# Three convolution groups tap by tap on VectorE, merged diagonal score steps, last block in halves

## What was changed

The first token tile's channel groups 0 to 2 are no longer convolved by TensorE. VectorE does them with one instruction per tap, 31 for each group, multiplying a shifted view of `upad` by a per-channel weight and adding to a float32 sum; their shifted copies are no longer made (13 sets of 16 transfers are left of 16), and a small load of `tap_w` is new. In VectorE's order 93 taps (K) stand between the evictions of the projections and in the first two attention tiles. The last diagonal key block (128 columns) is put in one step with the second (384 columns): one pair of banks, one exp of 2x512, so that 144 steps are left of 160. Of the last output block, the first 512 columns are finished first, and its residual sum and squares are taken in halves; the block before it is finished by VectorE in place of ScalarE and GpSimd. The order strings and the bank and slot strings are new throughout.

```diff
-STEPS = [(h, t, j) for h, t in TILES for j in range(4 * t + 4)]
+def key_blocks(h, t):
+    whole = [(h, t, ((j, 0),)) for j in range(4 * t + 1)]
+    return whole + [(h, t, ((4 * t + 1, 0), (4 * t + 3, 384))), (h, t, ((4 * t + 2, 0),))]
+
+STEPS = [s for tile in TILES for s in key_blocks(*tile)]
...
+TAPPED = [(0, cc) for cc in range(3)]
+TAPS = [(*p, k) for pair in (TAPPED[:2], TAPPED[2:]) for k in range(CONV_K) for p in pair]
...
     "dve": (
-        "0Xvvqgvvuvq1q2u3v46quv5guvuuuuuu7u8uuuuuygqyyyrlodsmrlgfoFTdsmCfqCFCMrqCloTdVsmfFqrlyTodgsAmAUqfUyFATUgyrAlodsmfFryoldgTsmfqFCMCrCClgTodVUsm"
...
+        "0Xvvqgvkuqvv2q13uv46ugvqu5vuKKu7KKKKuKKuKKKKKu8uKKuKKKuKKKKKKKuKKuKKKKuKKKKuKKKKKKgKKKqKKKKKKKKKKKKKKKKKKKKKKKKKKKKyKrloKKdKKsmrlgfoFTdKKsmK"
+        "KKKKKKKKKKKKCMfqFCCqrloTdVsmqfFrylToCdAgsmUqAfyUAFTgAUyrlodsmfFryoldgTsmfCFCMqrCogClTdVsUmqfFrlqodyTsgmqAAUfUyAAFTUgyroldsmfrlyoUgFdTCsmCqM"
...
+    tap_sum = [A.alloc_at("taps", [128, 512], F32, epi_off + 2048 * n) for n in range(2)] + [ycf[0][:, cc, :] for cc in (2, 3)]
...
             for i in steps:
...
+                for j, at in parts:
+                    c0 = 128 * max(0, j - 4 * t)
+                    for c, bank in enumerate(plan.bank["scores", i]):
+                        pr = slice(c * 64, (c + 1) * 64)
+                        ins = e.matmul(ps[bank][:, at:at + 512 - c0], kT[hs][pr, j * 128:(j + 1) * 128], qT[hs][pr, t * 512 + c0:(t + 1) * 512],
+                                       start=near(t, parts[0][0]) is None, stop=True, skip_group_check=True)
...
+            elif kind == "tap":
+                t, cc, k = a
+                acc = tap_sum[cc] if cc > 1 else tap_sum[cc][:, :]
+                u = upad[:, cc, t * 512 + k:t * 512 + k + 512]
+                w = tapw[:, cc, k:k + 1]
...
+                if k == 0:
...
+                    e.tensor_scalar(out=acc, in0=u, scalar1=w, scalar2=convb[:, cc:cc + 1], op0=ALU.mult, op1=ALU.add).then_inc(signals["tap"], 1)
+                else:
+                    q.wait_ge("tap", no["tap", t, cc, k - 1])
+                    e.scalar_tensor_tensor(out=acc if k < CONV_K - 1 else ycf[t % 2][:, cc, :], in0=u, scalar=w, in1=acc,
+                                           op0=ALU.mult, op1=ALU.add).then_inc(signals["tap"], 1)
...
-            for c0, c1 in ((0, KC - 1), (KC - 1, KC)):
+            for c0, c1 in ((0, KC - 1), (KC - 1, KC)) if k < NTB - 1 else ((0, KC),):
...
+                    if k == NTB - 1 and hf == 0:
+                        ins.then_inc(signals["out_half"], 1)
...
+            elif kind == "resid0":
...
+                q.wait_ge("out_half", 1)
+                e.scalar_tensor_tensor(out=hres[sl][:, 0:512], in0=xres[k % NXR][:, 0:512], scalar=ALPHA, in1=ps[plan.bank["out", k][0]][:, :],
+                                       op0=ALU.mult, op1=ALU.add, accum_out=halves[:, 0:1]).then_inc(signals["resid0"], 1)
...
-                by = ("added" if k == NTB - 2 else "ends", k, i)
+                    by = ("ends", k, i)
```

More of the change, by code:

```diff
@@ L69 @@
 TILES = [(h, t) for h in range(4) for t in TORDER]
-STEPS = [(h, t, j) for h, t in TILES for j in range(4 * t + 4)]
+def key_blocks(h, t):
+    whole = [(h, t, ((j, 0),)) for j in range(4 * t + 1)]
+    return whole + [(h, t, ((4 * t + 1, 0), (4 * t + 3, 384))), (h, t, ((4 * t + 2, 0),))]
+STEPS = [s for tile in TILES for s in key_blocks(*tile)]
+LAST = {(h, t): n for n, (h, t, _) in enumerate(STEPS)}
 ACC = (0, 1, 2)
@@ L87 @@
-        "mmoommmmmoo"),
+        "iiiiiiiiiiiiiiiiiiiiivvvvkgqiiiiiiiiiiiiiiiivviiibqikvavbvkvqbaigRvvavvkqbavvbbbaabaaabbabbaabbaababassspgpspsqssspsppkppsskpppsspspkpsspCps"
+        "sgssppssppssppsptspppkssMpsqssppqssptpsVppssqpsppssCssppstpppsgpspsqsspCsppksstpppsgppssCspksspkpssCppssgpspptpsskssMpsppqppssgpspsptpssVpsp"
+        "qpssqppssCspstpsgppspsqpppssCsskpstppgpsspCsspkspkpssCppssgppsspptpskssMppsqpsspgsppspptsspVsqppssqpssCspptsppgssppscsppsppsCsscpssptpspgssp"
+        "pCsspcpsppcpsspCssgppstpscpppssMscpsspgppstspVpcpccccccctcctmmmmmmmmmoommommommmmomommoommmmmmoommmommommmmoommmmmoo"),
@@ L110, in acc_place @@
+TH_SLOTS = "0020233102120110002230023100210323100232303013022302130231023120"
+GATE_SLOTS = "0123203121021023"
 def acc_place(c, rr):
@@ L127, in pieces @@
     tc = [(t, cc) for t in range(4) for cc in range(4)]
+    convs = [x for x in tc if x not in TAPPED]
     gates = {"pe": [tc[i] for i in (0, 1, 2, 3, 4, 5, 8, 9, 6, 10, 11, 7, 12, 13, 14, 15)],
@@ L137, in pieces @@
           "q": unit("q", q), "k": unit("k", k), "g": unit("ga", ga), "v": unit("v", range(NTB)), "b": unit("b", mt), "a": unit("a", mt),
-          "c": unit("gc", gates["pe"]), "C": each("conv", tc), "M": each("mean", range(4)), "V": each("var", range(4)), "R": [("rows",)],
+          "c": unit("gc", gates["pe"]), "C": each("conv", convs), "M": each("mean", range(4)), "V": each("var", range(4)), "R": [("rows",)],
           "s": each("scores", range(len(STEPS))), "p": each("pv", range(len(STEPS))), "t": each("tr", TILES), "m": each("mg", merge_units()),
@@ L144, in pieces @@
            "L": each("lnv", range(4)), "R": each("rstd", range(4)), "G": each("sig", [(*u, p) for u in merge_units() for p in range(2)]),
-           "Q": each("sqr", range(NTB)), "N": each("nrm", blocks), "Z": [("scaled", a, 0), ("scaled", a, 1)]}
+           "Q": each("sqr", range(NTB)), "N": each("nrm", blocks), "h": [("sqr0", b)]}
     dve = {"X": [("castx",)], "0": [("setup",)], "1": [("eyes2",)], "2": [("lhsg",)], "3": [("gfar",)], "4": [("grow",)], "5": [("bt8",)], "6": [("lamq",)],
            "7": [("neglam",)], "8": [("late",)], "v": each("v_dve", V_DVE), "q": each("q", q), "g": each("sga", ga), "u": each("u", mt),
-           "c": each("gcv", gates["dve"]), "y": each("y", tc), "M": each("msq", range(4)), "V": each("var_sb", range(4)), "C": each("cen", tc),
+           "c": each("gcv", gates["dve"]), "y": each("y", convs), "K": each("tap", TAPS), "k": [("tapw",)], "M": each("msq", range(4)), "V": each("var_sb", range(4)), "C": each("cen", tc),
            "A": each("aff", tc), "U": each("uc", tc), "r": each("rs", TILES), "l": each("rl", TILES), "o": each("o1", TILES),
@@ L152, in pieces @@
            "i": each("st1", range(NTB)), "j": each("st2", range(NTB)), "h": each("sh", blocks), "G": each("gain_dve", range(8)),
-           "H": each("gain2", (12, 13)), "D": each("add_dve", range(8)), "n": [("neg", a), ("neg", b)],
-           "z": [("cent", a, 0), ("cent", a, 1), ("cent", b, 0), ("cent", b, 1)], "E": [("ends", b, 0), ("ends", b, 1)]}
+           "H": each("gain2", (12, 13)), "D": each("add_dve", (*range(8), 12, 13)), "n": [("neg", a), ("neg", b)],
+           "z": [("cent", a, 0), ("cent", a, 1), ("cent", b, 0), ("cent", b, 1)], "E": [("ends", a, 0), ("ends", a, 1), ("ends", b, 0), ("ends", b, 1)], "P": [("resid0", b)]}
     loads = [x for k in range(1, 4) for x in (("x0", k), ("wv", k), ("wh0", k))] + [("x1", k) for k in range(4)]
@@ L159, in pieces @@
             "S": each("scl", tc), "c": each("gcm", tc), "m": each("mt", merge_units()), "r": each("rp2", range(NTB)),
-            "G": each("gain_pool", range(8, 12)), "D": each("add_pool", range(8, 14)), "Z": [("added", a, 0), ("added", a, 1)]}
-    sp = {"f": each("first", ("x", "wv", "wh")), "1": [("small",)], "2": [("gscr",)], "u": each("u4", tc), "n": [("ln",)], "x": each("ldx", range(NTB)),
+            "G": each("gain_pool", range(8, 12)), "D": each("add_pool", range(8, 12))}
+    sp = {"f": each("first", ("x", "wv", "wh")), "1": [("small",)], "2": [("gscr",)], "w": [("tapw_in",)], "u": each("u4", convs), "n": [("ln",)], "x": each("ldx", range(NTB)),
           "s": each("st", [(k, 0) for k in blocks] + [(a, 0), (a, 1), (b, 0), (b, 1)])}
@@ L225, in banks @@
             self.bank[item] = banks[0] if len(banks) == 1 else tuple(banks)
-            begins = kind not in ("init", "pv") and item not in self.begun or kind == "init" and a[1] == 0 or kind == "pv" and STEPS[a[0]][2] == 0
+            begins = kind not in ("init", "pv") and item not in self.begun or kind == "init" and a[1] == 0 or kind == "pv" and STEPS[a[0]][2][0][0] == 0
             self.emptied[item] = [by.get(b) for b in banks] if begins else []
             if kind == "pv":
-                h, t, j = STEPS[a[0]]
-                if j == 4 * t + 3:
+                h, t, _ = STEPS[a[0]]
+                if a[0] == LAST[h, t]:
                     by.update({bank: ("osb", h, t, i) for i, bank in enumerate(ACC)})
@@ L360, in build @@
     convw_d = dt_in("conv_w", [128, 16, NQ])
+    tapw_d = dt_in("tap_w", [128, 4, CONV_K])
     convb_d = dt_in("conv_b", [128, 4])
@@ L391, in build @@
     eye32 = A.alloc("eye32", [128, 32], F32)
+    tapw = A.alloc("tapw", [128, 4, CONV_K], F32)
     convb = A.alloc("convb", [128, 4], F32)
@@ L467, in build @@
     nmr = [A.alloc("nmr", [128, 2], F32) for _ in range(NSL)]
+    halves = A.alloc("halves", [128, 3], F32)
     assert A.p <= epi_off
@@ L485, in th_of, with y_done @@
```

(138 more changed lines are left out.)

71 lines of the change are left out of this document (31 added, 40 removed).

## What the kernel has to compute

```python
proj = h @ w_in                                  # x is (8, 2048, 1024); one element per core
q, k, v, g_attn, glu, g_conv, gates = split(proj)
# branch A: 4 heads, two score maps per head, q and k 64 wide, v 128 wide
s = q k^T * 64**-0.5 + t5_bias(distance), causal
p = softmax(s)[0] - lam * softmax(s)[1]
y_attn = (rms_norm(p @ v) * (1 - lambda_init) * silu(g_attn)) @ w_attn_proj
# branch B: 512 channels
u = a * sigmoid(b)                               # glu split in a, b
y[t] = sum_{j<31} u[t - 30 + j] * conv_w[j] + conv_b     # causal, depthwise
y_conv = (silu(layer_norm(y)) * silu(g_conv)) @ w_conv_proj + b_conv_proj
# merge
out = (sigmoid(gate_attn) * y_attn + sigmoid(gate_conv) * y_conv) @ w_out
h = layer_norm(ALPHA * h + out)
```

## Baseline

| what | value |
|---|---|
| time, median of 3 | 630.32 us |
| profiled execution: its own time | 630.66 us |
| profiled execution: span of the slowest core (core 6) | 629.0 us |
| spans of the 8 cores | 623.8 to 629.0 us |
| PE busy | 586.7 us, 93% |
| VectorE (DVE) busy | 290.3 us, 46% |
| ScalarE (ACT) busy | 304.0 us, 48% |
| GpSimd (POOL) busy | 210.2 us, 33% |
| granted TensorE clock, core 6 | 0.992 |

### Its profile

One profiled execution on the slowest core, in us unless ns is written; L12 is line 12 of the kernel. 1 busy time (PEld: TensorE's weight loads), 2 busy tenths in 40 slices (PEclk: granted clock), 3 DMA queues, 4 the chain that ended last, 5 costly groups with the idle time before them and its releaser, 6 DMA issues.

```text
span 629.0 us, 12214 instructions; the slowest of 8 cores (623.8 to 629.0 us)
## 1 busy us (share of the span) xinstructions
PE 586.7 (93%) x4221; PEld 309.3 (49%) x4282; DVE 290.3 (46%) x525; ACT 304.0 (48%) x464; POOL 210.2 (33%) x211
## 2 busy tenths in 40 slices
PE   3998999999999999999999988799999999999993
PEld 1443444455555465555554553344444444477781
DVE  1123215213655456645655468732225346365476
ACT  2111111368797878777977663322123315424342
POOL 7000000003252315322533647364212222235974
PEclk9999999999999999999999999999999999999997
DMA  9996171012301112221011644529400033033432
GB/s 169 165 153 118 34 139 31 14 51 54 79 18 45 48 38 31 75 55 36 6 41 28 101 81 123 101 34 202 100 33 35 1 113 123 0 135 135 140 129 102
DMA packets 28192, 48.98 MB, mean 78 GB/s; under 512 B 6079, under 2 KB 19428, under 8 KB 27748
## 3 DMA queue, kind: packets, MB, share of 16 engines
q0 software_dynamic: 8592, 19.20, 19.4%
q1 hardware_dynamic: 19540, 28.98, 15.1%
HBM read 50.13 MB, written 8.39 MB: 93 GB/s over the span
## 4 chain that ended last, share of the span: by engine, by line
PE 73%; DMA 9%; issue 5%; DVE 4%; ACT 4%; POOL 4%; SPq 1%; POOLq 0%; DVEq 0%; ACTq 0%
PE pd L528 43%; PE pd L641 9%; PE pd L692 9%; PE pd L621 5%; DMA xT<-xt 5%; PE pd L583 4%; DMA bcp<-b_conv_proj 2%; PE pd L611 2%; DMA wout<-w_out 2%; DVE upad L975 1%; ACT th L736 1%; POOL xT L1116 1%; ACT pT L766 1%; ACT osb L774 1%; PE pd L649 1%
## 5 line engine op out<-in xcount | busy, mean ns | idle before, releaser
L766 ACT ACTIVATE pT<-pd 128x1024 bf16<-128x1024 f32 (+3 forms) x160 | 138.4, 900 | 38.1 <-PE pd L621 33.1
L528 PE MATMUL pd<-xT,wg 128*128 128x512 bf16 (+1 forms) x629 | 116.6, 336 | 2.4 <-DVE th L849 1.9
L813 ACT ACTIVATE sg<-pd 128x512 f32<-128x512 f32 (+1 forms) x80 | 39.1, 509 | 100.5 <-PE pd L528 76.8
L528 PEld LDWEIGHTS pd<-xT,wg 128*128 128x128 bf16 x640 | 62.4, 98 | 51.4 <-issue 3.0
L1207 POOL TENSOR_TENSOR mergedT<-sg,sg 128x512 bf16<-128x512 f32 (+1 forms) x40 | 46.9, 1175 | 104.5 <-DVE sg L1040 52.0
L641 PE MATMUL pd<-vaug,pT 128*128 128x130 bf16 x1088 | 80.2, 221 | 1.6 <-ACT osb L774 1.3
L528 PE MATMUL pd<-xT,wh 128*128 128x512 bf16 x310 | 74.1, 379 | 4.8 <-DVE oaT L1028 1.9
L641 PEld LDWEIGHTS pd<-vaug,pT 128*128 128x128 bf16 x1088 | 64.6, 98 | 27.8 <-issue 20.2
L736 ACT ACTIVATE th<-pd 128x512 f32<-128x512 f32 x48 | 28.4, 600 | 65.3 <-PE pd L528 51.7
L692 PE MATMUL pd<-wout,mergedT 128*128 128x512 bf16 x249 | 56.2, 379 | 0.6 <-DMA wout<-w_out 0.2
L528 PE MATMUL pd<-xT,wab 128*128 128x512 bf16 x251 | 56.1, 379 | 0.3
(11 more groups left out here) (124 smaller groups left out, 723.2 us busy)
## 6 DMA issues: line engine op xcount, KB each, us to landing
xres<-x SPq DMA_DIRECT2D x16, 512.0 KB, 5.8
y<-hres SPq DMA_DIRECT2D x14, 512.0 KB, 3.0
u<-upad SPq DMA_DIRECT2D x192, 33.8 KB, 1.9
wg<-w_gate POOLq DMA_DIRECT2D x8, 512.0 KB, 6.4
wh<-w_head POOLq DMA_DIRECT2D x3, 768.0 KB, 7.8
u<-upad SPq DMA_DIRECT2D x64, 33.7 KB, 1.9
wab<-w_ab POOLq DMA_DIRECT2D x4, 512.0 KB, 17.4
xT<-xt POOLq DMA_DIRECT2D x2, 1024.0 KB, 32.8
```

Source lines behind the costliest of these rows:

```text
L528: ins = e.matmul(out, left(c), right(c), start=(c == 0), stop=(c == n - 1))
L766: e.activation(out=pT[i % 4][:, :, 0:ncol], in_=src[:, :, 0:ncol], func=AF.Exp, scale=SCALE).then_inc(signals["exp"], 1)
L813: e.activation(out=sg[p][plan.sg[ti, lo, m]][:, 0:w], in_=ps[plan.bank["mg", ti, lo, m][p]][:, 0:w], func=AF.Sigmoid).then_inc(signals["si ...
```

## A guess before measuring

The prediction took TensorE to bound the kernel from 80 to 140 us, busy 59.4 of 60.0 us. It summed 630.3 - 5.7 - 1.5 - 1.0 + 2.0 = 624.1, rounded to 624 us, with a range of 620.5 to 629.

## On the chip

Slower: a run takes 1.7% more time than it did.

| | before | after |
|---|---|---|
| time, median | 631.07 us | 641.9 us (641.27 to 642.8) |
| ratio to the kernel before | | 1.0173 (1.0154 to 1.0191) |
| profiled execution: its own time | 630.66 us | 641.36 us |
| span of the slowest core | 629.0 us | 639.5 us (core 3) |
| VectorE busy | 290.3 us | 352.4 us |

The kernel became 10.8 us slower. The last row of the table says where the time went: attention began 2.2 us earlier and ended 12.1 us later. From there to the end both kernels need nearly the same (629.0 - 374.4 = 254.6 us before, 639.5 - 386.5 = 253.0 us after).

The account below looks back on a forecast made before the run.

Parts of the forecast that it names:

- I put down 2 us: First layer norm's chain and evictions TensorE waits for come late by one or two taps; several banks hide most: 2 us lost.
- strongest way to the other side: Start of attention: VectorE's in-order taps hold TensorE, 10 us against 8.2 gained, about 632 us; chance of slower 0.08.
- The price of a tap: 93 taps on VectorE at 0.686 us each, as an operation of the same form and width: 64 us.
- The convolutions: TensorE's sixteen convolutions cost 30.6 us, 1.91 us each; three fewer give 5.7 us.
- Merging: Score matmuls: no columns taken away, only 16 changes of step with their waits, 0.1 us each: 1.5 us gained.
- tail: Kernel's end: last power no longer waits for GpSimd's addition, half of residual and squares done early: 1.0 us gained.

## Review

### Why the prediction was wrong

The prediction forecast 624 us, 6 us faster; the kernel took 641.9 us, 10.8 us slower.

**The main cause.** VectorE had no room for the third of the three groups. It was busy 88.5 of the 96 us from 80 to 176 us, doing 93 taps beside its evictions and the first attention tiles' normalisation. The last tap, on which the mean of the first layer norm (four matmuls of TensorE) waits, ended at 175.9 us; TensorE had reached the mean at 164.7 us and stood idle for 12.75 us, and its next matmuls ran at half the clock. With the last 14 taps left out the kernel took 629.35 us, and with the third group back on TensorE 628.4 us. Where the mean stands in TensorE's order matters little: with the mean moved behind other work, and the evictions that this work needs put among the last taps, its wait fell by 7.0 us to 5.7, but some 4.0 us of this went into other waits, most of them for VectorE, and the kernel still took 641.7 us.

**The step that failed: "I put down 2 us" for what the taps give back.** The prediction had set 64 us of taps against 43.8 us of idle VectorE, and trusted that several PSUM banks hide most of the lateness that the 20 us over would cause. With six taps left the kernel took 625.5 us, so the other 87 cost 16.4 us in place of 2. What fitted the idle time cost little (with two groups, 62 taps, the kernel took 628.4 us, and some 1.2 us of that are the taps' share). The banks did not hide the last tap, whose result TensorE needed at a set point of its order, and the 20 us over ended in that one wait. Its strongest way to the other side, half of the 20 us on TensorE's path, came near the mechanism, a run of taps that holds TensorE; it gave that 10 us, and the prediction gave slower a chance of 0.08.

**The price of a tap was too low for the third group.** The prediction took 0.686 us for each. Two groups in turn cost 0.67 us a tap, the third alone 0.85 us; alone, each tap waits for the one just ahead of it. Two timeline rows of the changed kernel, 16 taps in turn and 9 alone:

```profile
125.89 10.68 DVE L983 SCALAR_TENSOR_TENSOR taps<-upad,tapw,taps 128x512 f32<-128x512 bf16 x16
...
138.46 7.59 DVE L983 SCALAR_TENSOR_TENSOR ycf<-upad,tapw,ycf 128x512 f32<-128x512 bf16 x9
```

That is 10.68 / 16 = 0.67 and 7.59 / 9 = 0.84 us; over 31 taps 0.85 in place of 0.686 us is about 5 us, ahead of the point where TensorE waits. The page "VectorE: DVE Perf Modes" of the Trainium skill, in the section "The DRAIN you can't avoid", says of eight copies in a row that a semaphore after each costs nothing extra. For taps of which each waits on the one just ahead and reads its sum, this trace shows 0.17 to 0.19 us more than for taps that wait on the one before last, and the measurement decides; whether the wait or the reading of a sum just written makes it was not tried.

**The clock was left out.** Windows of the changed kernel on TensorE: busy time, then granted clock.

```profile
165.00:170.00 5.00, 0.00 (x0) 0.87 0.00 0
170.00:175.00 5.00, 0.00 (x0) 0.50 0.00 0
175.00:180.00 5.00, 2.56 (x13) 0.50 0.00 0
180.00:185.00 5.00, 5.00 (x32) 0.76 0.00 0
185.00:190.00 5.00, 4.92 (x43) 1.00 0.00 0
```

In the idle stretch the granted clock fell to 0.50, the level of 1.2 GHz. TensorE was at work again from 177.4 us, but the clock read 0.50 up to 180 us and 0.76 as the mean of the next five, and 1.00 only from 185 us on. The busy time in the two windows behind the wait came at 0.50 and 0.76, which costs about 2.56 x 0.50 + 5.00 x 0.24 = 2.5 us. The Trainium skill says in "TensorE: Matmul & The Clock Gate", Part 1, that an idle array falls to 1.2 GHz. The trace agrees, with 0.50 from 170 us on.

**The convolutions were sized nearly right.** 5.7 us was forecast for three fewer; with 16 convolutions and no taps the kernel took 630.54 us and with 13 convolutions and six taps 625.5 us, which is 5.0 us.

**Merging and tail gave nothing.** For the merged score steps 1.5 us were forecast, from 16 changes of step at 0.1 us each (which is 1.6), and 1.0 us for the new end of the kernel. With all convolutions back on TensorE, and these two and the new orders kept, the kernel took 630.54 us, 0.9987 (0.9969 to 1.0004) of the kernel before. The merging's gain is not to be seen beside TensorE's waits for exps, which rose from 0.6 to 5.3 us in that kernel; that merging made them, and not the new orders around it, wasn't tried. The end of the changed kernel:

```profile
623.78 1.23 DVE L1185 TENSOR_TENSOR hres<-hres,lnb 128x1024 f32<-128x1024 f32 x1
...
625.55 0.72 POOL L1284 TENSOR_TENSOR mergedT<-sg,sg 128x256 bf16<-128x256 f32 x1 [3.79 <-DVE sg L1092]
...
626.41 4.04 PE L715 MATMUL pd<-wout,mergedT 128*128 128x512 bf16 x18 [1.01 <-POOL mergedT L1284]
...
634.97 0.55 POOL L1289 TENSOR_TENSOR nmr<-bst,mhalf 128x1 f32<-128x1 f32 x1 [3.41 <-DVE bst L1136]
635.62 1.42 DVE L1169 SCALAR_TENSOR_TENSOR hres<-xres,nmr,lnb 128x512 f32<-128x512 f32 x2 [0.80 <-POOL nmr L1289]
```

The power no longer waits for an addition, as foreseen, and from the end of the last output matmul to the end it is 639.5 - 630.45 = 9.05 us against 629.0 - 619.4 = 9.6. But VectorE also took over an addition of an earlier block (1.23 us), which stands ahead of the last merge product; that comes later, and TensorE waits 1.0 us for it. From the first matmul of the last two output blocks to the end it is 639.5 - 622.2 = 17.3 us against 629.0 - 612.6 = 16.4: 0.9 us more, not 1.0 less.

### What to carry to other kernels

Idle time of an engine is room only up to the point where another engine needs the result: add up the moved work and that engine's own work from its first input to that point, and count what is over as lost, as most of it was here (16.4 us for some 20 us over). Look for the largest part that still fits; here two of the three groups, with merging and tail, gave about 2.5 us, and the third turned this into a loss of 10.8 us. When such a wait has been found, see whether the work that could be moved ahead of it needs the full engine too; here it did, and a wait shorter by 7.0 us left the time as it was.

### What the runs showed of the hardware that was not expected

VectorE operations of the same form on 128x512 were issued every 0.67 us when each waited on the one before last, and every 0.85 us when each waited on the one just ahead, while the profile gave about 0.74 us as the median of one in both cases. These durations thus overlap in one case and leave gaps in the other; a chain is priced by the distance between starts. Six taps of the changed kernel were longer, up to 1.53 us: the pairs that started at 148.33, 151.23 and 160.88 us took 2.39, 2.19 and 2.19 us, while GpSimd worked on tensors of 128x512 from 147.97, 151.47 and 161.10 us.

```profile
L983 DVE SCALAR_TENSOR_TENSOR ycf<-upad,tapw,ycf x30: 739/750/1531, 138.5 to 175.1; 128x512 f32<-128x512 bf16 x30
```

That GpSimd's work made them so long was not tried.
